# Retention's output product as block products: four tiles as two pairs, four tiles in the joined stage

## The chip, the cores and the metric

One core of one Trainium2 chip runs the kernel. The metric is the device time of one execution in microseconds, as the median of several runs. The core has TensorE (PE, matrix products), VectorE (DVE), ScalarE (ACT), GpSimd (POOL) and SyncE (SP, which here only issues loads). They run side by side and wait for each other by semaphores.

## The reference

The network is a chain of blocks on 512 latent and 256 context tokens of width 1024, all in float32. The place of the change is the end of the retention mixer in the first block's second layer: gated, normalised retention outputs of width 2048 are multiplied by w_out (2048 x 1024), then comes the residual sum with a norm, a second norm, and the first product of the convolutional feed-forward part.

```python
def retention_output(o, g, gn_g, w_out):
    ...
    on = ((o - mu) * lax.rsqrt(var + EPS)).reshape(B, N, RET_V_WIDTH) * gn_g.astype(jnp.float32)
    return (jax.nn.silu(g) * on.astype(g.dtype)) @ w_out
...
x = x + gate * rmsnorm(y, g);  h = modulate(rmsnorm(x, g'), shift, scale);  conv_ffn(h, ...)
```

The shifts, scales and gates (the modulation, "ada") are products of a conditioning vector with large matrices. They depend on nothing else and are computed in pieces beside other stages.

## The kernel before

Tensors lie feature-major: a tile is 128 features by all tokens. The program is a list of stages made in plan(). Each engine works through the stages in order, and after each stage drains and waits at a barrier (stage_met) for the other three. SP is not part of the barrier, so loads run ahead over stage ends.

**The ring.** Weights come through a ring of 8 places of 512 KB (k.ring, SLOTS = 8). Each load is a unit with a running number u and goes to place u % 8. SP issues the load of unit u only when the semaphore unit_used has reached u - 7, that is, when unit u - 8 has been used. PE raises unit_used behind the last matmul that reads a unit. PE waits for slot_loaded of a place before it reads it.

**Ada chunks.** ModSet holds one third of one layer's modulation. It is 16 units, in four chunks of 4 units. ModSet.chunk is eight cheap matmuls with two stationary columns (L292), which wait for all four units of the chunk, and for mod_sums_ready where the bank is also the bank of the turn. After the fourth chunk ACT copies four rows (take, L304), PE turns them by four transposes (turn, L313), and DVE finishes them (finish, L323 to L333).

**The output product before** is a ModLinear stage: five of the eight tiles of 128 output features, each 16 matmuls of 128x512 (L638), in two half tiles of 8. Behind each of the first eight half tiles stands one ada chunk; the last tile has none. The order of units is one weight unit, four ada units, one weight unit, and so on.

**The joined stage** (Seam) multiplies the other three tiles. It goes over the tokens in two parts of 256 (L808, 16 matmuls per tile and part). Meanwhile the norms run: a sum over the features at fixed places in PE's order (L779, L784), a root on ACT, multiplications on DVE, a shift on ACT (L838). It then multiplies the first four tiles of ffn_in1 for the two token parts ("head"), each of which needs its part's norms. For the finished tiles of the stage before, DVE squares and sums at the start (L896 to L899); for its own tiles ACT squares and POOL adds (L882).

**BlockLinear** (and its child PlainBlocks) is the other form of such a product, used before for several stages. Two output tiles are computed as a pair with seven block products in place of eight (a Strassen scheme). Output rows, features and tokens are each halved. DVE makes sums of the weight blocks (sum_up, L1479 to L1484, four operations per slot), and once per stage differences of the right operand (Halves.differ, L1094, four per chunk group). PE computes P1, P2, P6, P7, P5, P3, P4, in this order (L1415, 128x256 each where only latent tokens count). DVE adds the products into the output (L1543). Features are taken in groups of four blocks; one pair with one group is a slot m, with self.nc groups per pair. A slot loads two units, then those of its ada chunks. PE takes a slot's seven products and then its chunks. P1 and P2 read the first unit only. P6 needs two of DVE's sums. P4 raises unit_used by two. Where a set's four chunks are complete, the turn stands after P2 of the next slot, or, if there is none, at the stage's end.

Of the kernel before, what the change touches and what calls it, by code (L numbers as in the profile page):

```python
# [27 lines left out]
P = 128  # L28
D = 1024
KD = D // P  # L30
T = 512
# [18 lines left out]
LAT, CTX = (0, T), (T, L)  # L50
# [136 lines left out]
class Stage:  # L187
    def sync(self, sp): pass
    def tensor(self, pe): pass
    def vector(self, dve): pass  # L190
# [757 lines left out]
class Head:  # L948
# [8 lines left out]
    def tiles(self, p):  # L957
        return list(range(self.n))
# [369 lines left out]
class BlockLinear(Stage):  # L1328
# [39 lines left out]
    def source(self, t, q):  # L1368

        if self.kt == KD:  # L1370
            return self.w[t + self.t0], UC
        c0, cn = self.chunks[q]
        return self.w[t].rearrange("p (h x) -> p h x", h=2)[:, :, c0 * P:(c0 + cn) * P], 2 * cn * P

    def out(self, p):
# [143 lines left out]
    def vector(self, dve):  # L1519
        k, hw = self.k, self.hw  # L1520
        if self.halves.fresh(self):
            self.halves.differ(dve, lambda: self.sum_up(dve, 0))
        else:
            self.sum_up(dve, 0)
        for p in range(self.n):
            for m in range(p * self.nc, (p + 1) * self.nc - 1):
                self.sum_up(dve, m + 1)
            self.use(dve, p - 1)
            for m in range(p * self.nc, (p + 1) * self.nc):
                self.finish_rows(dve, m)  # L1530
            self.restore(dve, p, 0)
            a, b = self.out(p)
            a0, a1, b0, b1 = a[:, 0:hw], a[:, hw:2 * hw], b[:, 0:hw], b[:, hw:2 * hw]
            last = self.product + 6 * ((p + 1) * self.nc - 1)

            def ready(n):
                dve.wait_ge(k.sig("product_ready").sem, last + n)

            def added(n):
                dve.wait_ge(k.sig("block_added").sem, self.added + 7 * p + n)  # L1540

            def add(out, bank, part):
                dve.tensor_tensor(out, k.ps[:, bank, 0:hw], part, ALU.add).then_inc(k.sig("block_added").sem, 1)  # L1543

            dve.wait_ge(k.sig("first_copied").sem, self.copied + p + 1)
            ready(3)
            add(a1, self.P6, a0)
            added(1)
            add(a0, self.P2, a0)
            ready(4)  # L1550
            add(b1, self.P7, a1)
            self.restore(dve, p, 1)
            ready(5)
            added(3)
            add(a1, self.P5, a1)
            ready(6)
            added(4)
            add(a1, self.P3, a1)
            self.sum_up(dve, (p + 1) * self.nc)
            dve.wait_ge(k.sig("unit_used").sem, self.part_u[(p + 1) * self.nc - 1] + 2)  # L1560
            add(b0, self.P4, b1)
            added(6)
            add(b1, self.P5, b1)
            if self.norm is not None:
                self.norm.scale(dve, p)
        self.use(dve, self.n - 1)
        self.finish_rows(dve, self.n * self.nc)
# [2628 lines left out]
def plan(k, d, out):  # L4196

    F = k.free
    st = [Load(k, d)]
    add = st.append  # L4200

    sets = [[ModSet(k, l, t, d[f"ada{l}"]) for t in range(3)] for l in range(3)]
# [3 lines left out]
    tiles = lambda v: [v[:, t] for t in range(v.shape[1])]  # L4206
# [8 lines left out]
    both, latent = ((0, 256, 0), (256, 256, 0), (T, L, 1)), ((0, 256, 0), (256, 256, 0))  # L4215
    Yo, raw = k.at(F, KD, N), k.at(F + FT * N + 6 * N, 4, N)
# [12 lines left out]
    O = k.at(F, 16, T)  # L4229
    for half in range(2):  # L4230
        q, QK, V = F + 8192, k.at(F + 8192, 8, N), k.at(F + 8192 + 6144, NTT, 1024)
        spans = ((LAT,),) * 4 + ((LAT, CTX),) * 4
        if half == 1:
# [5 lines left out]
    add(load)  # L4239
    add(GatedBlocks(k, d["ret_g"], 16, Halves(k, k.H, 0, T // 2, F + 8192), F + 11264, O, O, ACT.Silu))  # L4240
    Yo = k.at(F + 8192, KD, T)
    add(ModLinear(k, d["ret_out"], O, sets[1][2:3] + sets[2][0:1], (1,) * 8 + (0, 0),
                  tiles(Yo)[0:5], kt=16, spans=(LAT,)))
    raw = k.at(F + FT * N + 6 * N, 4, T)
    add(Seam(k, d["ret_out"], O, Yo, 5, (1, 2), (1, 4, 3), latent, Head(k, d["ffn_in1"], 4, 2, tiles(raw)),
             F + 12288, kt=16))
    add(ConvLinear(k, d["ffn_in1"], 2 * FT - 4, hid, "cw1", "cb1", F + FT * N, spans=(LAT,), t0=4, head=tiles(raw)))
    add(ContextNorm(k, load, 2, 1, 0, F + FT * N))
    O, Y = k.at(F, KD, T), k.at(F + 4096, KD, T)
# [14 lines left out]
    raw = k.at(off + 8 * N, 2, N)  # L4264
# [5 lines left out]
    for g in range(4):  # L4270
# [9 lines left out]
                    sets=sets[2][1:2], counts=(1,) * 4))  # L4280
    add(PlainBlocks(k, d["w_bs"], 8, Halves(k, Y, 0, T // 2, F + 16384), F + 24576, YS))
    add(GatedBlocks(k, d["gates"], 8, hidden, F + 24576, YS, YS, ACT.Sigmoid, add=YA, t0=8,
                    sets=sets[2][2:3], counts=(1,) * 4))
    Yo = k.at(F, KD, T)
    m = MoeMemory(k, d["consts"][:, BCON["iota"][0]:BCON["iota"][0] + P + MAXB], F)
# [11 lines left out]
def build(nc, d, out, upto=None, dump=None):  # L4297
    with ExitStack() as ctx:
        k = Core(nc, ctx)
        stages = plan(k, d, out if dump is None else None)  # L4300
        if upto is not None:
            stages = stages[:upto]
# [189 lines left out]
```

## Time and profile before

| | us |
|---|---|
| median of 3 runs (4065.22 to 4068.37) | 4067.3 |
| the profiled execution | 4060.44 |
| its span | 4058.6 |
| PE busy | 3755.1 (93%) |
| DVE busy | 1764.4 (43%) |
| ACT busy | 844.7 (21%) |
| POOL busy | 900.7 (22%) |

Times in rows are microseconds from the span's start. A row of a timeline has start, length, engine, line, operation, operands and a count; where the engine was idle before it, the idle time and what ended it stand in brackets. PE is the matmul itself, PEld the weight load beside it. Consecutive rows overlap by a few hundredths, since ends of matmuls are modelled, so distances are best taken from start to start.

### The profile page before, as it was taken

The page shows a single profiled execution, that of the slowest core. Times are in us where ns is not written, and L with a number is a line of the kernel's source. Part 1 is how long each engine was busy: PE and PEld are TensorE (multiplying, and loading weights), DVE is VectorE, ACT ScalarE, POOL GpSimd, SP SyncE. Part 2 cuts the span into 40 slices and gives each one's busy share as a digit, 9 for nine tenths or more (in the row PEclk, how much of TensorE's full clock was granted, in tenths as well). Part 3 has the DMA queues.
Part 4 walks back from the last instruction along what each step waited for, and adds up shares of the span by engine and source line. Part 5 has one row for each costly group of instructions (what it writes and reads, how often), then busy time and mean ns, then how long its engine had stood idle before and what let it go on. Part 6 is the DMA issues. An engine that isn't in the chain of part 4 may idle for free. (4 is left out here: it accounts for less than half of the span.)

```text
span 4058.6 us, 41236 instructions
## 1 busy us (share of the span) xinstructions
PE 3755.1 (93%) x14920; PEld 2397.7 (59%) x14920; DVE 1764.4 (43%) x2884; ACT 844.7 (21%) x1784; POOL 900.7 (22%) x1261
## 2 busy tenths in 40 slices
PE   7988999999999898999989998999999979999994
PEld 3545755555675457577878746656577754444442
DVE  4233475562453345137663546455565441111115
ACT  1124310000122111020010415444410221111111
POOL 1024132210010010004410024200000125555555
PEclk9989999999999999999999999899999979999996
DMA  6211111124221111522222208511123338999985
GB/s 226 83 68 62 57 52 52 62 73 173 91 66 42 50 42 63 199 81 73 83 89 93 68 31 324 231 36 37 47 104 145 114 116 348 405 388 395 384 348 199
DMA packets 137225, 568.19 MB, mean 140 GB/s; under 512 B 20974, under 2 KB 30190, under 8 KB 120448
## 3 DMA queue, kind: packets, MB, share of 16 engines
q0 software_dynamic: 56400, 314.29, 19.6%
q1 hardware_dynamic: 80544, 251.51, 17.6%
q8 instruction: 91, 1.49, 0.1%
q10 hardware_dynamic: 144, 0.52, 0.0%
q14 instruction: 46, 0.38, 0.0%
HBM read 534.58 MB, written 82.84 MB: 152 GB/s over the span
## 5 line engine op out<-in xcount | busy, mean ns | idle before, releaser
L1415 PE MATMUL ps<-arena 128*128 128x256 f32 (+1 forms) x2828 | 744.5, 424 | 40.9 <-DVEq L4311 21.4
L1415 PEld LDWEIGHTS ps<-arena 128*128 128x128 f32 x2828 | 542.8, 193 | 247.7 <-DVEq L4311 24.7
L1177 PE MATMUL ps<-arena 128*128 128x384 f32 (+1 forms) x2240 | 610.0, 435 | 12.8 <-DVE arena L1291 9.9
L1177 PEld LDWEIGHTS ps<-arena 128*128 128x128 f32 x2240 | 426.4, 191 | 196.2 <-DVE arena L1291 11.8
L808 PE MATMUL ps<-arena 128*128 128x256 f32 x2088 | 460.6, 381 | 15.2 <-ACT arena L838 10.5
L808 PEld LDWEIGHTS ps<-arena 128*128 128x128 f32 x2088 | 398.0, 191 | 74.8 <-issue 11.2
L3926 PE MATMUL ps<-arena 128*64 128x512 f32 (+1 forms) x1152 | 384.9, 599 | 14.1 <-DMA arena<-w_gate_up,arena 12.3
L3926 PEld LDWEIGHTS ps<-arena 128*64 128x64 f32 (+1 forms) x1152 | 147.5, 164 | 213.7 <-issue 211.3
L1543 DVE TENSOR_TENSOR arena<-ps,arena 128x256 f32<-128x256 f32 (+1 forms) x280 | 130.8, 468 | 252.5 <-PE ps L1415 249.7
L1739 PE MATMUL ps<-arena 128*128 128x512 f32 x504 | 220.6, 599 | 15.2 <-DVEq L4311 12.3
L882 POOL TENSOR_TENSOR arena<-arena 128x256 f32<-128x256 f32 x43 | 42.1, 980 | 791.7 <-ACT arena L868 725.3
L1291 DVE TENSOR_TENSOR arena<-ps,arena 128x384 f32<-128x384 f32 (+1 forms) x280 | 132.8, 489 | 158.5 <-PE ps L1177 154.7
L3941 PE MATMUL ps<-arena 128*64 128x512 f32 (+1 forms) x576 | 195.5, 595 | 0.9 <-DVE arena L4049 0.9
L4035 DVE TENSOR_TENSOR arena<-ps,arena 128x256 f32<-128x256 f32 x54 | 22.9, 425 | 383.2 <-ACT arena L3982 358.6
L1739 PEld LDWEIGHTS ps<-arena 128*128 128x128 f32 x504 | 96.4, 192 | 138.4 <-issue 123.9
L3001 PE MATMUL ps<-arena 128*128 128x512 f32 (+1 forms) x448 | 156.2, 506 | 1.9 <-DMA arena<-xbc 1.9
L1246 POOL TENSOR_TENSOR arena<-arena 128x512 f32<-128x512 f32 x40 | 54.3, 1356 | 434.3 <-DMA arena<-ffn_in 358.1
L1221 ACT ACTIVATE arena<-arena 128x768 f32<-128x768 f32 (+1 forms) x44 | 32.5, 739 | 500.9 <-DVE arena L1270 500.9
L3001 PEld LDWEIGHTS ps<-arena 128*128 128x128 f32 x448 | 85.3, 192 | 72.3 <-issue 64.1
L3941 PEld LDWEIGHTS ps<-arena 128*64 128x64 f32 (+1 forms) x576 | 70.7, 163 | 87.5 <-issue 86.4
L4042 DVE COPY arena<-ps 128x512 f32<-128x512 f32 x54 | 37.3, 691 | 190.5 <-PE ps L3941 190.5
L2206 POOL DMA_DIRECT2D arena<-consts x4 | 2.2, 562 | 481.9 <-DVEq L4311 393.0
(424 smaller groups left out, 4864.1 us busy)
## 6 DMA issues: line engine op xcount, KB each, us to landing
arena<-ada SPq DMA_DIRECT2D x144, 512.0 KB, 4.7
y_rows<-arena POOLq DMA_DIRECT2D x12, 4096.0 KB, 67.3
arena<-ffn_in SPq DMA_DIRECT2D x88, 512.0 KB, 3.6
arena<-ffn_out SPq DMA_DIRECT2D x32, 512.0 KB, 5.6
arena<-ret_qk SPq DMA_DIRECT2D x16, 512.0 KB, 4.0
arena<-ret_v SPq DMA_DIRECT2D x16, 512.0 KB, 3.5
arena<-ret_g SPq DMA_DIRECT2D x16, 512.0 KB, 4.5
arena<-ret_out SPq DMA_DIRECT2D x16, 512.0 KB, 5.3
```

Source lines behind the costliest of these rows:

```text
L808: mm = pe.matmul(k.ps[:, n % 4, 0:w], lhsT=k.ring[:, u % SLOTS, (c % 8) * P:(c % 8 + 1) * P], rhs=x[:, c, o:o + w], start=c == 0, stop=c = ...
L882: pool.tensor_tensor(acc, acc, self.sq[:, n % 4, :], ALU.add).then_inc(k.sig("tail_added").sem, 1)
L1177: mm = pe.matmul(k.ps[:, bank, 0:hw], lhsT=a[:, c * P:(c + 1) * P], rhs=b[:, c, :], start=c == 0, stop=c == 3)
L1246: pool.tensor_tensor(s1, a21, a22, ALU.add).then_inc(k.sig("weights_summed").sem, 1)
L1291: dve.tensor_tensor(out, k.ps[:, bank, 0:hw], part, ALU.add).then_inc(k.sig("block_added").sem, 1)
L1415: mm = pe.matmul(k.ps[:, bank, 0:hw], lhsT=a[:, c * P:(c + 1) * P], rhs=b[:, c0 + c, :], start=q == 0 and c == 0, stop=q == self.nc - 1 an ...
L1543: dve.tensor_tensor(out, k.ps[:, bank, 0:hw], part, ALU.add).then_inc(k.sig("block_added").sem, 1)
L1739: mm = pe.matmul(out, lhsT=a[:, c, :], rhs=b[c], start=c == 0, stop=c == 3)
L3001: mm = pe.matmul(self.out(n, s, w), lhsT=k.ring[:, u % SLOTS, c * P:(c + 1) * P], rhs=k.H[:, c, o:o + w], start=c == 0, stop=c == KD - 1)
L3926: mm = pe.matmul(k.ps[lo:hi, self.BANK[j], :], lhsT=m.xT[:, j, c, lo:hi], rhs=m.WG[slot][:, c, :], start=c == 0, stop=c == KD - 1)
L3941: mm = pe.matmul(k.ps[lo:hi, 4 + half, :], lhsT=m.hT[:, j, f * P + lo:f * P + hi], rhs=m.WD[slot][:, f, half * T:(half + 1) * T], start=f ...
L4042: dve.tensor_copy(m.y[:, j, T:2 * T], k.ps[:, 5, :]).then_inc(k.sig("y_taken1").sem, 1)
```

## The change

The ModLinear stage becomes a PlainBlocks stage: four tiles as two pairs, in two chunk groups each (kt = 16, so eight feature blocks per half, in groups of four). That is four slots of 28 matmuls of 128x256. All eight ada chunks stand in it, two behind each slot. The joined stage gets four tiles in place of three. The weight loads of the block stage take, for each of the tile's two stored halves, 512 of 1024 columns. For all stages with more than one chunk group (this one, ffn_out0, ffn_out1), DVE now finishes a modulation set ahead of the weight sums of the next slot in place of behind all sums of the pair.

```diff
@@ BlockLinear.source
         c0, cn = self.chunks[q]
+        if self.kt == 2 * KD:
+            return self.w[2 * t:2 * t + 2, :, c0 * P:(c0 + cn) * P].rearrange("h p x -> p h x"), 2 * cn * P
@@ BlockLinear.vector
         for p in range(self.n):
             for m in range(p * self.nc, (p + 1) * self.nc - 1):
+                self.finish_rows(dve, m)
                 self.sum_up(dve, m + 1)
             self.use(dve, p - 1)
-            for m in range(p * self.nc, (p + 1) * self.nc):
-                self.finish_rows(dve, m)
+            self.finish_rows(dve, (p + 1) * self.nc - 1)
@@ plan
-    add(ModLinear(k, d["ret_out"], O, sets[1][2:3] + sets[2][0:1], (1,) * 8 + (0, 0),
-                  tiles(Yo)[0:5], kt=16, spans=(LAT,)))
+    add(PlainBlocks(k, d["ret_out"], 4, Halves(k, O, 0, T // 2, F + 12288, kt=16, keep=True), F + 20480, Yo, kt=16,
+                    sets=sets[1][2:3] + sets[2][0:1], counts=(2,) * 4))
-    add(Seam(k, d["ret_out"], O, Yo, 5, (1, 2), (1, 4, 3), latent, Head(k, d["ffn_in1"], 4, 2, tiles(raw)),
+    add(Seam(k, d["ret_out"], O, Yo, 4, (1, 2), (1, 4, 3), latent, Head(k, d["ffn_in1"], 4, 2, tiles(raw)),
```

PE's order over the two stages, before: the end of the output product's stage (L638 are plain matmuls, L292 chunks, L313 a turn) and the joined stage (L808, with the two sums L779 and L784).

```order
L638 MATMUL ps<-arena 128x512 x8
L313 MATMUL ps<-arena 128x128 x4
L638 MATMUL ps<-arena 128x512 x8
L808 MATMUL ps<-arena 128x256 x53
L779 MATMUL ps<-arena 128x256
L808 MATMUL ps<-arena 128x256 x28
L784 MATMUL ps<-arena 128x256
L808 MATMUL ps<-arena 128x256 x20
```

The same engine and place in the changed kernel, from the third slot on (L1417 are block products; line numbers are two higher than before):

```order
L1417 MATMUL ps<-arena 128x256 x8
L313 MATMUL ps<-arena 128x128 x4
L1417 MATMUL ps<-arena 128x256 x20
L292 MATMUL ps<-arena 2x512 x16
L1417 MATMUL ps<-arena 128x256 x28
L292 MATMUL ps<-arena 2x512 x16
L313 MATMUL ps<-arena 128x128 x4
L808 MATMUL ps<-arena 128x256 x69
L779 MATMUL ps<-arena 128x256
L808 MATMUL ps<-arena 128x256 x28
L784 MATMUL ps<-arena 128x256
L808 MATMUL ps<-arena 128x256 x36
```

Chunks now stand two in a row, the second turn stands last in its stage, and the joined stage has 16 more matmuls in each of its tail parts. SP's order of loads over the same place, before (ret_out are the output product's weights, ada the modulation's):

```order
L621 DMA arena<-ret_out 128x1024
L621 DMA arena<-ada 128x1024 x4
L621 DMA arena<-ret_out 128x1024 x2
L765 DMA arena<-ret_out 128x1024 x6
L765 DMA arena<-ffn_in 128x1024 x4
```

and in the changed kernel:

```order
L1400 DMA arena<-ret_out 128x2x512 x2
L1404 DMA arena<-ada 128x1024 x8
L765 DMA arena<-ret_out 128x1024 x8
L765 DMA arena<-ffn_in 128x1024 x4
L1161 DMA arena<-ffn_in 128x1024 x4
```

A step of the ring was one weight unit and four ada units; it is now two and eight.

## Rows read from the trace of the kernel before

**Rows 1.** The page: its head and the first engine of part 1.
```profile
span 4058.6 us, 41236 instructions
PE 3755.1 (93%) x14920; PEld 2397.7 (59%) x14920; DVE 1764.4 (43%) x2884; ACT 844.7 (21%) x1784; POOL 900.7 (22%) x1261
```
**Rows 2.** Timeline of PE, the output product's stage and the joined stage.
```profile
1656.69 8.84 PE L638 MATMUL ps<-arena 128*128 128x512 f32 x16 [3.38 <-DVEq L4311]
...
1667.29 7.15 PE L638 MATMUL ps<-arena 128*128 128x512 f32 x16
...
1745.20 23.14 PE L808 MATMUL ps<-arena 128*128 128x256 f32 x106 [0.72 <-ACTq L4311]
...
1768.62 12.25 PE L808 MATMUL ps<-arena 128*128 128x256 f32 x56
1780.70 0.59 PE L784 MATMUL ps<-arena 128*128 128x256 f32 x2
...
1807.31 15.74 PE L808 MATMUL ps<-arena 128*128 128x256 f32 x64 [4.53 <-ACT arena L838]
```
**Rows 3.** Timeline of PE, the gate stage of the second block.
```profile
3000.24 15.11 PE L1415 MATMUL ps<-arena 128*128 128x256 f32 x56 [5.56 <-DVEq L4311]
3015.28 1.90 PE L292 MATMUL ps<-arena 128*2 128x512 f32 x16
3017.10 12.38 PE L1415 MATMUL ps<-arena 128*128 128x256 f32 x56
3029.41 1.90 PE L292 MATMUL ps<-arena 128*2 128x512 f32 x16
3031.24 12.38 PE L1415 MATMUL ps<-arena 128*128 128x256 f32 x56
...
3057.68 1.90 PE L292 MATMUL ps<-arena 128*2 128x512 f32 x16
3062.06 0.66 PE L313 MATMUL ps<-arena 128*128 128x128 f32 x4 [2.48 <-ACT arena L304]
3063.38 50.37 PE L1415 MATMUL ps<-arena 128*128 128x256 f32 x224 [0.66 <-DVEq L4311]
```
**Rows 4.** Timeline of PE, hyb_out's stage, with two chunks in a row.
```profile
383.40 1.90 PE L292 MATMUL ps<-arena 128*2 128x512 f32 x16
387.11 1.90 PE L292 MATMUL ps<-arena 128*2 128x512 f32 x16 [1.81 <-DMA arena<-ada]
390.04 10.56 PE L638 MATMUL ps<-arena 128*128 128x512 f32 x32 [1.03 <-DMA arena<-hyb_out]
400.53 1.90 PE L292 MATMUL ps<-arena 128*2 128x512 f32 x16
404.91 3.53 PE L292 MATMUL ps<-arena 128*2 128x512 f32 x16 [2.48 <-DMA arena<-ada]
```
**Rows 5.** Timeline of SP's queue (load issues) over the same stretch.
```profile
383.50 0.33 SPq L621 DMA_DIRECT2D arena<-ada  x1
385.35 0.33 SPq L621 DMA_DIRECT2D arena<-hyb_out  x1
```
**Rows 6.** The loads of ret_g between 1560 and 1660: issue ns, then landing.
```profile
L1398 SPq DMA_DIRECT2D arena<-ret_g x8: 328/380/432, 1568.6 to 1605.3; - x8
...
DMA to landing us min/median/max: 3.5/4.0/4.5
```
**Rows 7.** The loads of ffn_out between 890 and 1060: landing.
```profile
DMA to landing us min/median/max: 3.9/6.8/8.0
```
**Rows 8.** Stretches: length, busy time of each engine, granted clock, DMA share, GB/s.
```profile
404.00:409.00 5.00, 4.09 (x18) 0.83 (x19) 0.00 (x0) 0.48 (x1) 0.00 (x0) 0.66 0.99 365
```
**Rows 9.** Timeline of all engines at the gate stage's start: DVE's rows.
```profile
3000.28 2.49 DVE L1094 TENSOR_TENSOR arena<-arena 128x1024 f32<-128x1024 f32 x2
3002.68 0.69 DVE L1479 TENSOR_TENSOR arena<-arena 128x512 f32<-128x512 f32 x1
```
**Rows 10.** Timeline of PE in ffn_out0: the chunk behind the first finish.
```profile
991.80 1.90 PE L292 MATMUL ps<-arena 128*2 128x512 f32 x16
```

## The prediction

> **What bounds the kernel now.** I read the page first: span 4058.6 us [rows 1], PE busy for 93% of it, so the time is PE's work plus the gaps between it. Then PE's own timeline over the two stages that the change touches [rows 2]. There a 128x512 float32 matmul of the program shows as two records, so "x16" is eight matmuls. The reader is to see that the output product's stage has almost no idle time: from its first matmul at 1656.69 to the first of the joined stage at 1745.20 are 88.5 us, made of 80 plain matmuls (7.15 us for eight once the clock is up, 8.84 for the first eight after an idle of 3.38), eight ada chunks and two turns. The joined stage has one real gap, 4.53 us before the second head part. So here the time is what PE is given to do, and anything that makes PE wait is added whole. Last I looked for stages that already do what the new one will: the gate stage of the second block, with block products and ada chunks [rows 3], and the one place before this in which two ada chunks stand in a row [rows 4, 5].
>
> **What PE loses and gains.** Removed: the tile whose product moves, and the difference between four plain tiles and two pairs. Four plain tiles are 64 matmuls of 512 columns, or 128 of 256; two pairs by 7 products are 4 slots (2 pairs x 2 chunk groups) x 28 = 112 of 256. A slot costs 12.31 us (3029.41 less 3017.10 [rows 3]). The first slot of a stage costs 15.04 (3015.28 less 3000.24), because P6 waits for the differences of the right operand and the clock is low after the idle before it; the stage of before starts after a like idle. An ada chunk costs 1.83 (3031.24 less 3029.41 [rows 3]). A turn inside the stage is about 0.5 (0.66 as a record [rows 3], partly overlapped).
> Without any new wait: 15.04 + 3 x 12.31 + 8 x 1.83 + 0.5 = 67.1 us.
>
> **What stands at the end.** Before, two plain half tiles lie behind the last chunk and hide the ACT copies of its sums and the turn. Now nothing does: PE must wait for ACT, turn, and DVE must finish before the stage barrier. The gate stage ends just so: its last chunk starts at 3057.68 and the next stage at 3063.38, 5.70 us, of which the chunk is 1.83; that leaves 3.9 us (idle 2.48, turn, 0.66 for the barrier [rows 3]). 67.1 + 3.9 = 71.0 us, and this would be 17.5 less than 88.5.
>
> **What the joined stage gets.** One more tile in each of two parts, 32 matmuls of 128x256. 28 of them take 12.08 us there (1780.70 less 1768.62 [rows 2]), so 32 take 13.8 us. Nothing hides them, since PE is not idle in the tail phases. The gap of 4.53 us follows the norm chain of the second part, which starts only behind that part's last tile and has the same 32 head matmuls as cover; it stays. DVE has four tiles to square in place of five, off the path. Up to here the change is worth 13.8 - 17.5 = -3.7 us: the arithmetic saved is 16 matmuls of 256 columns, about 7 us, and the start and the tail of a block stage take half of it back.
>
> **The new wait: ten units in a ring of eight.** A slot now loads two weight units, four for chunk c0 and four for chunk c1, in this order. A load may be issued only when the unit eight places before it is used. So the last two units of c1 are asked for when P4, the last product of the slot, is done, and c1 is needed 1.83 us later, behind c0. Before, a weight unit and four ada units made five to a step, and the ring held the next step too; PE did not wait there [rows 2]. The hyb_out stage has nine units to a step (one weight unit, eight ada), and there the last one comes too late: SP issues it at 383.50, PE starts c1 at 387.11 after an idle of 1.81, and the second time, 400.53, c1 starts at 404.91 after 2.48 [rows 4, 5]. That is one unit, 3.6 to 4.4 us after the release. Here it is two. Pairs issued into idle queues, those of ret_g, land in 3.5 to 4.5 us each [rows 6], and the second is issued up to 0.43 us after the first, so the pair is in after about 4.9 us. c1 starts 5.0 us after P4's end in place of 1.83: 3.1 us of idle, in each of the four slots.
> Behind c1 stands P1 of the next slot. Its weight unit is asked for at c0's end, 1.9 us after P4. In hyb_out the like unit was issued at 385.35 and PE started on it at 390.04, 4.7 us later, with one ada unit ahead of it; ffn_out, with the same rows of half the length and ada units around it, had 3.9 to 8.0 us, median 6.8 [rows 7]. I take 5.5 to 6.0, between these, so P1 could start 7.4 to 7.9 us after P4's end. c1 itself ends at 6.9 at the full clock. If the clock has fallen to 1.2 GHz, c1 takes 3.5 us and ends at 8.5. Both are seen: after 1.81 us of idle c1 took 1.90, after 2.48 it took 3.53, with a mean granted clock of 0.66 in those microseconds [rows 4, 8]. My idle is longer than either, so I hold the low clock for the likelier.
> Without the wait P1 would start 3.66 after P4 (two chunks). So each of the first three slots loses 3.7 to 4.8 us, and the fourth, where no P1 follows, 3.1 to 4.8. I take 4.4 for each of three and 4.1 for the last, 17.3 us. Bounds: below, the 2.9 that hyb_out lost with one unit (390.04 less 383.4 less 3.7) in all four, 11.6; above, a pair that lands a microsecond later and the second weight unit later still, so that P6 waits for DVE's sums (0.69 us each [rows 9]), 5.9 in each, 23.6.
>
> **A rule weighed.** The rows give 4.9 us for the pair. The Trainium skill, DMA: Bandwidth & Descriptors, section Anatomy of one DMA, fits a fixed part of about 2.0 us and the bytes at 436 GB/s (for the GpSimd path); for two units of 512 KB this is an estimate of 4.4 us, and the four waits would be 2 us shorter together. This case's rows are longer: the shortest landing of one such unit in them is 3.5 us [rows 6], where the fit gives 3.2.
>
> **DVE.** The stage's eight differences (1.24 us each, 2.49 a pair [rows 9]) and one set of sums (four of 0.69) are 12.7 us from the stage's start, and the next sums can't start before the first slot's P3, which ends four matmuls of 0.44 us before the slot does, 13.3 us in, so the second chunk group's differences are hidden. The other edit, DVE finishing a modulation set ahead of the sums of the next slot, matters in ffn_out0 and here: a chunk on bank 7 waits for that finish. In ffn_out0 PE has no idle time before that chunk [rows 10], so nothing is to be gained there. Here the finish in slot 2 comes after P2 and the turn, some 8 us before the chunk that needs it: nothing.
>
> **The sum.** New stage 71.0 + 17.3 = 88.3 us, against 88.5 before; joined stage +13.8; in all +13.6 us. The profiled execution took 4060.44 us and would take 4074.0; against the median of 4067.3 the forecast is 4080.9 us. What the products save is spent on waits for the ring, and the moved tile is paid on top.
>
> **Rivals.** (1) The wait is shorter: both units land in the shortest time seen, 3.5 us after each issue [rows 6], 3.9 after P4; c1 idles 2.1, the clock stays up, P1 finds its unit. 4 x 2.1 = 8.4, so -3.7 + 8.4 = +4.7, 4072.0. For it: half of ret_g's loads are at 4.0 or less. Against it: hyb_out's single unit took longer once. Chance 0.10. (By the Trainium skill's fit, page and section as above, an estimate, the sum would be +11.6, between this and the forecast.) (2) No wait at all, the other side: SP's loads are ahead and the change does what its count of products says, -3.7, 4063.6; it decides where the loss per slot is under 3.0 us (then the sum is within 8.1 us of before). Against it is the ring's count, ten units on eight places, which no order of landing can mend. Chance 0.03. (3) The wait is longer: weight units in rows of half the length share the queue with four ada units, P6 waits for the sums, and the low clock reaches into the joined stage (1.7 us, as 8.84 against 7.15 [rows 2]): -3.7 + 23.6 + 1.7 = +21.6, 4088.9. ffn_out's median of 6.8 speaks for it, the smaller number of ada units ahead here against. Chance 0.12. The forecast itself, +10 to +17, holds 0.75.
>
> **How the numbers follow.** Range 4074 to 4088: from the lower bound of 11.6 (+7.9, 4075.2) less the spread of the runs, to just short of rival 3's end. It leaves out rival 2, most of rival 1 and the tip of rival 3. About 0.2% (8.1 us) is what a measurement can tell. Faster by more than that: 0.01, since even without waits only 3.7 us are gained. Within: 0.03 + 0.10 of rivals 2 and 1. Slower: 0.86.
>
> **What would show it.** In the trace of after: four gaps of 2.5 to 4 us before the second chunk of each slot, released by the DMA of ada; chunks of some 3.5 us behind them; a tail gap near 2.5 us before the last turn, released by ACT; 69 + 28 + 36 + 26 + 33 matmuls in the joined stage and its gap of about 4.5 us in place; the new stage 85 to 92 us from its first matmul to the joined stage. If the second chunks follow the first ones at 1.83 us, the ring step is wrong and rival 2 holds. If the joined stage grows by less than 13 us, something there was waiting that I took for work.

## The result, and the profile after

| | before | changed |
|---|---|---|
| median, us (7 runs each) | 4065.77 | 4083.63 |
| lowest to highest | 4064.18 to 4071.12 | 4076.49 to 4094.86 |
| profiled execution | 4060.44 | 4083.63 |
| its span | 4058.6 | 4081.8 |

The ratio of the times is 1.0044, with a 95% interval from 1.0031 to 1.0056: the changed kernel is 13 to 23 us slower. The forecast was 4080.9 in a range of 4074 to 4088.

This is PE's timeline of the changed kernel over the same two stages as [rows 2]; an "x16" of L292 is one ada chunk, an "x56" of L1417 one slot.

```profile
1659.12 14.07 PE L1417 MATMUL ps<-arena 128*128 128x256 f32 x56 [3.38 <-DVEq L4313]
1673.11 1.90 PE L292 MATMUL ps<-arena 128*2 128x512 f32 x16
1678.15 1.90 PE L292 MATMUL ps<-arena 128*2 128x512 f32 x16 [3.14 <-DMA arena<-ada]
1680.59 12.38 PE L1417 MATMUL ps<-arena 128*128 128x256 f32 x56 [0.54 <-DMA arena<-ret_out]
1692.89 1.90 PE L292 MATMUL ps<-arena 128*2 128x512 f32 x16
1697.97 3.29 PE L292 MATMUL ps<-arena 128*2 128x512 f32 x16 [3.17 <-DMA arena<-ada]
1701.19 3.72 PE L1417 MATMUL ps<-arena 128*128 128x256 f32 x16
...
1713.93 1.90 PE L292 MATMUL ps<-arena 128*2 128x512 f32 x16
1718.95 3.59 PE L292 MATMUL ps<-arena 128*2 128x512 f32 x16 [3.12 <-DMA arena<-ada]
1722.47 13.47 PE L1417 MATMUL ps<-arena 128*128 128x256 f32 x56
1735.87 1.90 PE L292 MATMUL ps<-arena 128*2 128x512 f32 x16
1740.92 2.80 PE L292 MATMUL ps<-arena 128*2 128x512 f32 x16 [3.15 <-DMA arena<-ada]
1746.17 1.11 PE L313 MATMUL ps<-arena 128*128 128x128 f32 x4 [2.45 <-ACT arena L304]
1747.94 32.05 PE L808 MATMUL ps<-arena 128*128 128x256 f32 x138 [0.66 <-DVEq L4313]
...
1825.56 16.50 PE L808 MATMUL ps<-arena 128*128 128x256 f32 x64 [4.53 <-ACT arena L838]
1842.57 3.72 PE L1177 MATMUL ps<-arena 128*128 128x256 f32 x16 [0.51 <-ACTq L4313]
```

The reader sees four gaps of 3.12 to 3.17 us before the second chunk of each slot, all ended by the DMA of ada; three of the four chunks behind them are long (2.80 to 3.59 in place of 1.90); and a gap of 2.45 before the last turn. The page has PE at 3766.5 us busy in a span of 4081.8, 11.4 more than in [rows 1]; where that lies, the busy times of the two stages tell. First the kernel before, its output stage and its joined stage, then the changed kernel's (the columns are length, busy time of PE, PEld, DVE, ACT and POOL, granted clock, DMA share, GB/s).

```profile
1656.69:1745.20 88.51, 87.79 (x296) 33.43 (x297) 1.18 (x11) 7.61 (x13) 0.00 (x0) 0.98 0.71 247
1745.20:1823.56 78.36, 73.28 (x328) 62.95 (x329) 34.45 (x44) 23.19 (x57) 5.28 (x6) 0.98 0.15 47
```

```profile
1659.12:1747.94 88.82, 72.59 (x360) 47.95 (x360) 26.75 (x48) 5.38 (x10) 0.00 (x0) 0.89 0.62 228
1747.94:1842.57 94.63, 89.59 (x392) 77.15 (x393) 33.08 (x42) 24.51 (x61) 6.74 (x8) 0.94 0.18 57
```

PE is busy for 162.2 us of the two stages where it was busy for 161.1. The matmuls are 16 of 256 columns fewer (112 + 32 of 256 in place of 80 of 512), 6.9 us, which the lower granted clock (0.89 and 0.94 in place of 0.98) has eaten. In the output stage PE now idles for 16.2 us, before 0.7. The other 10 us of PE's busy time lie outside these stages, on as many matmul records as before: 5.6 of them ahead of ffn_out0 and 3.9 between the end of ffn_out1 and the last joined stage.

SP's queue, as [rows 5] for hyb_out, shows when the late units are asked for, DVE's row when the second weight unit was in, and SP's list of waits what kept the ada loads back (total us, times and longest between 1655 and 1750):

```profile
1673.21 0.80 SPq L1404 DMA_DIRECT2D arena<-ada  x2
1675.07 0.89 SPq L1400 DMA_DIRECT2D arena<-ret_out  x2
1681.97 0.69 DVE L1481 TENSOR_TENSOR arena<-arena 128x512 f32<-128x512 f32 x1 [10.61 <-DMA arena<-ret_out]
SPq L1404 <- PE ps L1417: 61.6, 5, 16.6
```

The two ada units are issued 0.1 us after the first chunk's start, that is at P4's end, and their chunk starts at 1678.15, 4.9 us later. The weight unit asked for at 1675.07 is used at 1680.59. The transfers themselves are not what is slow: in the 7 us before the first slot's chunks (1666 to 1673) the DMA share is 0.01, since SP waits for PE's block products (L1417), and the kernel before moved more (247 GB/s against 228 in this stage) without a gap.

From start to start, the output stage lasts 88.82 us (1747.94 less 1659.12) against 88.51 before, and the joined stage 94.63 (1842.57 less 1747.94) against 78.36. For the stage ahead (ret_g), PE's first product of it stands at 1556.50, 102.62 us before the output stage, against 102.70 before. The three stages together are 16.5 us longer, which is what the medians differ by (17.9) within their spread. The spans of the two profiled executions differ by 23.2. Of the other 6.7 us, 2.7 lie ahead of ffn_out0 and 3.6 between ffn_out1 and the last joined stage, where nothing was changed; of the two stages that only the second edit reaches, ffn_out0 is 0.2 us shorter and ffn_out1 0.25 us longer. Why these other stages took longer is not shown.

### The profile page after: what moved, and what is told of

Its sections match the earlier page's. It is cut to its first block and busy times, and to the rows that moved or that the text cites. A ratio compares the mean times of both kernels' runs of the same rounds, so it can differ in the third digit from the quotient of the medians.

```text
span 4081.8 us, 41553 instructions
## 1 busy us (share of the span) xinstructions
PE 3766.5 (92%) x15048; PEld 2433.3 (60%) x15048; DVE 1789.4 (44%) x2920; ACT 844.6 (21%) x1785; POOL 906.8 (22%) x1263
## 5 line engine op out<-in xcount | busy, mean ns | idle before, releaser
L1417 PE MATMUL ps<-arena 128*128 128x256 f32 (+1 forms) x3052 | 800.4, 424 | 44.7 <-DVEq L4313 24.7
L1417 PEld LDWEIGHTS ps<-arena 128*128 128x128 f32 x3052 | 588.7, 194 | 264.3 <-DVEq L4313 28.5
L1177 PEld LDWEIGHTS ps<-arena 128*128 128x128 f32 x2240 | 426.9, 191 | 195.8 <-DVE arena L1291 11.1
L808 PE MATMUL ps<-arena 128*128 128x256 f32 x2152 | 477.2, 383 | 15.2 <-ACT arena L838 10.5
L808 PEld LDWEIGHTS ps<-arena 128*128 128x128 f32 x2152 | 412.1, 192 | 76.8 <-issue 11.2
L3928 PE MATMUL ps<-arena 128*64 128x512 f32 (+1 forms) x1152 | 385.0, 599 | 13.3 <-DMA arena<-w_gate_up,arena 11.5
L1741 PEld LDWEIGHTS ps<-arena 128*128 128x128 f32 x504 | 96.5, 192 | 138.7 <-issue 124.4
L3003 PEld LDWEIGHTS ps<-arena 128*128 128x128 f32 x448 | 85.4, 192 | 72.5 <-issue 64.4
L1094 DVE TENSOR_TENSOR arena<-arena 128x1024 f32<-128x1024 f32 (+3 forms) x64 | 94.4, 1491 | 55.4 <-ACTq L4313 43.4
```

Source lines behind the costliest of these rows:

```text
L808: mm = pe.matmul(k.ps[:, n % 4, 0:w], lhsT=k.ring[:, u % SLOTS, (c % 8) * P:(c % 8 + 1) * P], rhs=x[:, c, o:o + w], start=c == 0, stop=c = ...
L1094: dve.tensor_tensor(out[:, at], x[:, at], y[:, at], ALU.subtract).then_inc(k.sig("halves_made").sem, 1)
L1177: mm = pe.matmul(k.ps[:, bank, 0:hw], lhsT=a[:, c * P:(c + 1) * P], rhs=b[:, c, :], start=c == 0, stop=c == 3)
L1417: mm = pe.matmul(k.ps[:, bank, 0:hw], lhsT=a[:, c * P:(c + 1) * P], rhs=b[:, c0 + c, :], start=q == 0 and c == 0, stop=q == self.nc - 1 an ...
L1741: mm = pe.matmul(out, lhsT=a[:, c, :], rhs=b[c], start=c == 0, stop=c == 3)
L3003: mm = pe.matmul(self.out(n, s, w), lhsT=k.ring[:, u % SLOTS, c * P:(c + 1) * P], rhs=k.H[:, c, o:o + w], start=c == 0, stop=c == KD - 1)
```

## The experiments

Each ratio is of medians, against runs of the kernel before that were made together with it. Since single runs of one kernel spread by 15 us and more, the distances in the traces, each of one profiled execution, are the sharper measure: ret_g, where it was not touched, took 102.1 to 102.7 us in six kernels. They are taken from start to start on PE: "ret_g" from its first product to the output stage, "output" from there to the joined stage, "joined" from there to the first matmul of the stage behind.

| kernel | ratio to before, 95% | ret_g | output | joined | sum less before's |
|---|---|---|---|---|---|
| before | | 102.70 | 88.51 | 78.36 | 0 |
| changed | 1.0044 [1.0031, 1.0056] | 102.62 | 88.82 | 94.63 | +16.5 |
| e1, chunks in ret_g | 0.9981 [0.9972, 0.9991] | 119.19 | 51.42 | 91.62 | -7.3 |
| e2, plain, chunks in ret_g | 0.9998 [0.9989, 1.0007] | 119.23 | 71.49 | 78.27 | -0.6 |
| e3, four plain tiles | 1.0003 [0.9994, 1.0013] | 102.62 | 77.71 | 92.37 | +3.1 |
| e4, one chunk a slot | 0.9992 [0.9983, 1.0001] | 111.07 | 61.98 | 95.21 | -1.3 |
| e6, six tiles, chunks in ret_g | 0.9997 [0.9988, 1.0006] | 119.67 | 75.65 | 71.32 | -2.9 |
| e7, two double slots | 1.0001 [0.9991, 1.0010] | 111.09 | 68.59 | 92.42 | +2.5 |
| e8, second edit only | 1.0002 [0.9993, 1.0011] | 102.11 | 88.52 | 78.25 | -0.7 |
| e9, eight units a slot | 0.9916 [0.9903, 0.9929], see below | 102.20 | 70.47 | 92.37 | -4.5 |
| e10, nine units a slot | 1.0003 [0.9993, 1.0013] | 102.21 | 77.45 | 92.29 | +2.4 |

**The theory and its rival.** Theory: the block form saves its matmuls, but the ring makes PE wait for c1 in each slot. Rival: the block form, or the longer joined stage, or two chunks in a row, is dear in itself.

**The ring's count alone (e9, e10).** PE's matmuls and their order stay as in the changed kernel; only the number of units that the second chunk of a slot loads is lowered, to two and to three. Half (in e10 a quarter) of those chunks' weights are left out, so these kernels compute other modulation values. Of the edit, with thin = 2 in e9 and 3 in e10:

```diff
+    thin = 4
+    def width(self, c):
+        return self.thin if c % 2 else 4
...
-        for j in range(4):
+        m = self.width(n)
+        for j in range(m):
...
-                               rhs=k.ring[:, (u + j) % SLOTS, h * T:(h + 1) * T], start=c == 0, stop=c == KD - 1)
-        mm.then_inc(k.sig("unit_used").sem, 4)
+                               rhs=k.ring[:, (u + j % m) % SLOTS, h * T:(h + 1) * T], start=c == 0, stop=c == KD - 1)
+        mm.then_inc(k.sig("unit_used").sem, m)
...
+    sets[1][2].thin = sets[2][0].thin = 2
```

> The changed kernel with the same matmuls in the same order on PE, but the second ada chunk of each slot reads only two units of weights, each twice, and only two are loaded: half of those chunks' weights are left out, so these modulation values are not the reference's. A slot's step in the ring is then eight units, which fit. Ring theory: no gap before the second chunk; the next slot's first weight unit is now asked for at P4's end, 3.66 us before it is needed, and lands in 3.5 to 4.2, so at most 0.6 us per slot; the late turn stays. Output stage 71 to 73 us in place of 88.8, joined stage 92 to 95; against the kernel before -2 to +1 us, against the changed kernel some -16. Rival (what holds up the second chunk is something else of two chunks in a row, such as the bank or PE's own queue): the gaps of 3.1 us stay, stage 88.

PE's timeline of e9; the two chunks of a slot now stand as one row, x32:

```profile
1657.83 14.07 PE L1423 MATMUL ps<-arena 128*128 128x256 f32 x56 [3.38 <-DVEq L4320]
1671.83 3.61 PE L298 MATMUL ps<-arena 128*2 128x512 f32 x32
1675.69 12.38 PE L1423 MATMUL ps<-arena 128*128 128x256 f32 x56 [0.25 <-DMA arena<-ret_out]
...
1728.30 30.05 PE L814 MATMUL ps<-arena 128*128 128x256 f32 x138 [0.66 <-DVEq L4320]
```

No gap before a second chunk is left, and the output stage lasts 70.47 us, 18.3 less than in the changed kernel. The forecast's sum "without the new wait" was 71.0. What is left are waits of 0.25 to 0.38 us for the next slot's weight unit. Against the kernel before the three stages are 4.5 us shorter, outside the -2 to +1 that was expected. The whole run is not comparable (median 4032.4): the expert stage had 544 matmul records of its second product in place of 576, as the router's choices hang on the modulation values. Only the stage distances are used. In e10 the expert stage had 576 records, as before.

> The same with three units for the second chunk of each slot (a quarter of those chunks' weights left out): nine units to a step, one more than the ring has. Ring theory: the second chunk starts when one load issued at P4's end lands, 3.6 to 4.3 us after it as in hyb_out, so gaps of 1.8 to 2.5 us, and mostly no fall of the clock. Loss per slot 2 to 3 us, output stage 79 to 83 us, against the kernel before +5 to +9 us, between the run with eight units and the changed kernel. Rival (the length of the gap does not depend on how many units are late, since they land together): gaps of 3.1 us as with ten units, +12 or more.

```profile
1669.97 1.90 PE L298 MATMUL ps<-arena 128*2 128x512 f32 x16
1673.67 1.90 PE L298 MATMUL ps<-arena 128*2 128x512 f32 x16 [1.80 <-DMA arena<-ada]
1675.50 12.38 PE L1423 MATMUL ps<-arena 128*128 128x256 f32 x56
```

With one unit late the gaps are 1.78 to 1.97 us, no chunk is long, and the output stage lasts 77.45 us, 1.5 under what was expected; against the kernel before the traces give +2.4 us where +5 to +9 was expected. Eight, nine and ten units in the ring of eight give 70.5, 77.5 and 88.8 us: 1.75 us per slot for the first unit too many and 2.8 for the second, which also brings the low clock. The rival "two chunks in a row are slow in themselves" falls, and so does "all late units land together".

**Half the dose (e7)**: chunks (2, 2, 0, 0) in the output stage, the other set in ret_g's first four slots.

```diff
-    add(GatedBlocks(k, d["ret_g"], 16, Halves(k, k.H, 0, T // 2, F + 8192), F + 11264, O, O, ACT.Silu))
+    add(GatedBlocks(k, d["ret_g"], 16, Halves(k, k.H, 0, T // 2, F + 8192), F + 11264, O, O, ACT.Silu,
+                    sets=sets[1][2:3], counts=(1,) * 4 + (0,) * 4))
...
-                    sets=sets[1][2:3] + sets[2][0:1], counts=(2,) * 4))
+                    sets=sets[2][0:1], counts=(2, 2, 0, 0)))
```

> The changed kernel with one set's chunks two and two behind the first two slots and none behind the last two; the other set's chunks in the first four slots of ret_g. Half the dose of the wait. Ring theory: two gaps of 3.1 us before the second chunk, each with its chunk of 1.9 to 3.6 us, none elsewhere, no late turn. Output stage 15.0 + 12.3 + 2 x 12.1 + 4 x 1.83 + 0.5 + 2 x 4.4 = 68.2 us, ret_g +8.7, against the kernel before 68.2 + 8.7 - 88.5 + 13.8 = +2.2 us, 4068. Rival (the gaps come from DMA traffic of four double slots in a row, not from the ring's count): smaller gaps than 2 us in the first slot, where the queues are idle, 4062.

```profile
1681.91 1.90 PE L292 MATMUL ps<-arena 128*2 128x512 f32 x16
1686.87 2.98 PE L292 MATMUL ps<-arena 128*2 128x512 f32 x16 [3.06 <-DMA arena<-ada]
1689.82 12.92 PE L1417 MATMUL ps<-arena 128*128 128x256 f32 x56
1702.67 1.90 PE L292 MATMUL ps<-arena 128*2 128x512 f32 x16
1707.64 3.26 PE L292 MATMUL ps<-arena 128*2 128x512 f32 x16 [3.07 <-DMA arena<-ada]
```

The output stage lasts 68.59 us against 68.2 expected. The first double slot, ahead of which the queues are idle (DMA share 0.00 from 1675.0 to 1681.8), has the same gap as the second (3.06 and 3.07), so the gap is not made by the traffic of four such slots.

**One chunk a slot (e4)**: as e7, but counts (1, 1, 1, 1) in the output stage.

> The changed kernel with one ada chunk in each of its four slots in place of two; the other set's four chunks stand in the first four slots of ret_g. Six units a slot fit the ring of eight. Ring theory: no gap before a chunk; the late turn stays (about 3.9 us at the end, idle 2.5 of it). Output stage 15.0 + 3 x 12.3 + 4 x 1.83 + 3.9 = 63.2 us, ret_g longer by 4 x 1.83 + 0.9 + 0.5 = 8.7; against the kernel before 63.2 + 8.7 - 88.5 + 13.8 = -2.8 us, 4063. Rival (chunks in block slots stall whatever their number): a gap of 3 us before each of the four chunks, 4070 or more.

No gap before a chunk is left, and the output stage lasts 61.98 us (expected 63.2). The end of it is of interest, and so is the start of the joined stage:

```profile
1721.31 1.90 PE L292 MATMUL ps<-arena 128*2 128x512 f32 x16
1725.68 1.11 PE L313 MATMUL ps<-arena 128*128 128x128 f32 x4 [2.47 <-ACT arena L304]
1727.45 32.44 PE L808 MATMUL ps<-arena 128*128 128x256 f32 x138 [0.66 <-DVEq L4314]
1759.72 0.59 PE L779 MATMUL ps<-arena 128*128 128x256 f32 x2
```

The late turn is slow (1.11 us, where 0.66 is seen elsewhere), and the first 69 matmuls of the joined stage need 32.27 us to L779. In e1, e3 and e7, whose output stages end without it, they need 29.89; but so they do in e9 and e10, which end with it at the full clock. With a last head part of 16.69 us this makes the joined stage 95.21 us long, and the sum -1.3 where -2.8 was expected.

**All chunks in ret_g (e1)**, one behind each of its eight slots.

```diff
-    add(GatedBlocks(k, d["ret_g"], 16, Halves(k, k.H, 0, T // 2, F + 8192), F + 11264, O, O, ACT.Silu))
+    add(GatedBlocks(k, d["ret_g"], 16, Halves(k, k.H, 0, T // 2, F + 8192), F + 11264, O, O, ACT.Silu,
+                    sets=sets[1][2:3] + sets[2][0:1], counts=(1,) * 8))
...
-    add(PlainBlocks(k, d["ret_out"], 4, Halves(k, O, 0, T // 2, F + 12288, kt=16, keep=True), F + 20480, Yo, kt=16,
-                    sets=sets[1][2:3] + sets[2][0:1], counts=(2,) * 4))
+    add(PlainBlocks(k, d["ret_out"], 4, Halves(k, O, 0, T // 2, F + 12288, kt=16, keep=True), F + 20480, Yo, kt=16))
```

> The changed kernel with all eight ada chunks moved out of the output product's stage into the stage before it (ret_g, block products in eight slots, one chunk each). The output product then loads only its eight weight units. Ring theory (the change is slow because two chunks and two weight units, ten units a slot, do not fit the ring of eight): the four gaps of 3.1 us, the long chunks behind them and the late turn are gone. Output stage 15.0 + 3 x 12.1 = 51.3 us in place of 88.8 in the changed kernel, ret_g longer by 8 x 1.83 + 8 x 0.2 + 0.5 = 17 us and some 0.5 at its end, joined stage 13.8 longer than in the kernel before. Sum against the kernel before: 51.3 + 17.5 - 88.5 + 13.8 = -5.9 us, some 4060. Rival (the block form or the longer joined stage is itself dear, or some wait elsewhere grew): still 10 us or more above the kernel before, 4076 or more, without any gap before a chunk.

```profile
1669.10 1.90 PE L292 MATMUL ps<-arena 128*2 128x512 f32 x16
1673.48 0.66 PE L313 MATMUL ps<-arena 128*128 128x128 f32 x4 [2.48 <-ACT arena L304]
1674.80 50.40 PE L1417 MATMUL ps<-arena 128*128 128x256 f32 x224 [0.66 <-DVEq L4313]
1726.22 30.05 PE L808 MATMUL ps<-arena 128*128 128x256 f32 x138 [1.02 <-DVEq L4313]
1756.11 0.59 PE L779 MATMUL ps<-arena 128*128 128x256 f32 x2
```

The output stage is one unbroken row of 51.42 us. The median is 4063.83 us against 4070.18 for the kernel before (12 and 35 runs), 0.2% less. Against the changed kernel it is 0.6% less, by the two ratios to the kernel before (0.9981 and 1.0044); the two were not run together.

**The control (e2)**: the kernel before, its eight chunks moved into ret_g in the same way, plain tiles.

> The kernel before with its eight ada chunks moved into ret_g, nothing else changed: the control for moving the chunks. PE has the same matmuls. Ring theory: nothing waits in either place, so the output stage is 14.6 + 1.0 shorter (about 73 us), ret_g 17 us longer, in all +1 to +2 us against the kernel before, 4067. Rival (chunks in ret_g are cheaper or dearer than in the plain stage, so that the gain of the kernel with block products and chunks in ret_g would be owed to the place of the chunks): more than 4 us off the kernel before.

No difference can be measured, and the trace says -0.6 us (+1 to +2 was expected). So the place of the chunks is worth nothing to the plain form, and e1's gain over it (4063.83 against 4069.77 us in medians run together, 6.7 us in the traces: 71.49 less 51.42 in the output stage, 91.62 less 78.27 given back in the joined one) is that of the block form with the fourth tile moved.

**Only the tile moved (e3)**: four plain tiles, four in the joined stage.

```diff
-    add(ModLinear(k, d["ret_out"], O, sets[1][2:3] + sets[2][0:1], (1,) * 8 + (0, 0),
-                  tiles(Yo)[0:5], kt=16, spans=(LAT,)))
+    add(ModLinear(k, d["ret_out"], O, sets[1][2:3] + sets[2][0:1], (1, 1, 1, 2, 1, 1, 1, 0),
+                  tiles(Yo)[0:4], kt=16, spans=(LAT,)))
```

> The kernel before with only the fifth tile moved: four plain tiles in the output product's stage, four in the joined stage. The eight ada chunks stay, one behind each half tile but the fourth, which has two, and the last, which has none. Theory: the moved tile costs in the joined stage what it saved in the plain one. Plain stage 14.2 us less and 2 to 4 us more at the double chunk (nine units in the ring of eight, as in hyb_out), joined stage +13.3 from its first matmul to the next stage, as in the run with all chunks in ret_g (91.6 against 78.4 us). In all +1 to +3 us against the kernel before, 4067 to 4069. Rival (the joined stage got 16.3 us longer in the changed kernel because a fourth tile brings a wait of its own): the joined stage near 94.6 us and +5 us or more.

The joined stage lasts 92.37 us, +14.0, not 94.6: the fourth tile brings no wait of its own. In the plain stage the one double chunk shows the same gap (1.91 us, and 1.20 before the next tile) with nine units.

**Six tiles (e6)**: e1 with three pairs, and two tiles in the joined stage.

> The run with all chunks in ret_g, with six tiles as three pairs and two tiles in the joined stage. Two more slots, +24.2 us; the joined stage loses two tiles, 2 x 13.3 = -26.5, but the norm chain of its first part has then 32 matmuls as cover in place of 64, so a second gap of some 4.5 us opens behind the tail phase, as before the second head part today, and one of 1.8 behind POOL's sum. Sum against the run with four tiles: -2.3 + 4.5 to 6.3 = +2 to +4 us; against the kernel before -5 to -2 us, some 4062. Rival (the chain is short enough for 32 matmuls): no second gap, 4057, the best kernel of the study.

```profile
1784.38 0.59 PE L808 MATMUL ps<-arena 128*128 128x256 f32 x2
1789.78 4.30 PE L808 MATMUL ps<-arena 128*128 128x256 f32 x10 [4.80 <-ACT arena L838]
...
1811.14 15.52 PE L808 MATMUL ps<-arena 128*128 128x256 f32 x64 [4.53 <-ACT arena L838]
```

A second gap of 4.80 us opens, as expected: the 32 matmuls of the second token part do not cover the norm chain of the first; the 48 of the kernel before do, and so do the 64 of the changed one. POOL's gap of 1.8 did not come. The trace gives -2.9 us against before, the median no measurable difference.

**Only the second edit (e8)**: DVE's finish ahead of the next sums, in the kernel before.

> The kernel before with only the second edit: DVE finishes a modulation set ahead of the next slot's weight sums. Theory: ffn_out0 is the only stage that it moves anything in, and PE had no idle time there, so nothing: within 1 us of the kernel before. Rival (the finish held up a chunk or the weight sums): PE's distance from the first chunk of ffn_out0 to the joined stage behind it changes by more than 1 us.

Ratio 1.0002 [0.9993, 1.0011]. In ffn_out0, the only stage it reaches there, the way from the first chunk to the joined stage is 149.50 us in both kernels (915.47 to 1064.97 before; 918.02 to 1067.52 here). In the changed kernel the edit has another part, which is read from the code and which no run here tests: with the old order, DVE's sums of the fourth slot would stand ahead of the finish of the first set; they wait for a weight load that SP may issue only when the third slot's first chunk is used; and that chunk waits for the finish. Each would wait for the other.

## Why the prediction was right, point by point

- **Products and chunks: right.** The four slots' products with the turn took 52.4 us (13.99, 12.30, 12.74, 13.40 from start to start) against 15.04 + 3 x 12.31 + 0.5 = 52.5. This is two errors that cancel: the first slot was 1.05 shorter than the gate stage's, the last 1.1 longer, since the clock was low at its start. The eight chunks, counted at 1.83, are the 14.6 of the sum.
- **The ring: right, and shown** by the doses of e9, e10 and e7 and by its absence in e4. The gap was forecast at 3.1 us and is 3.12 to 3.17. The next slot's P1 was forecast 7.4 to 7.9 us after P4, or 8.5 with the low clock; it came after 7.48, 8.30 and 8.54. The losses are 3.8, 4.6, 4.9 and 4.5 (the last from 1747.94 less 1735.87, less 3.66 for the chunks and 3.9 for the tail), 17.8 us against 17.3.
- **The rule weighed.** By the Trainium skill, DMA: Bandwidth & Descriptors, Anatomy of one DMA, the pair would have landed 4.4 us after its release (an estimate from its fit for the GpSimd path). The trace has the chunk start 4.9 us after the issue, so this case's own rows, which gave 4.9, were the better price.
- **The late turn: nearly right in its own place** (3.87 in e1's ret_g, where the forecast has 3.9; in the changed kernel the turn itself took 1.11 in place of 0.66), **but its price behind it was left to a rival.** The joined stage grew by 16.3 us, and the step put it at 13.8. With the clock up it grows by 13.3 to 14.0 (e1 against e2, e3 against before), so the price of the tile was right. Of the rest, 2.0 us are the low clock at the start: the first 69 matmuls took 31.89 us in the changed kernel (to L779 at 1779.83) against 29.89 in e1. This is the 1.7 us of rival 3, counted there only as a tip of the range. It belonged in the sum with a chance: of the four kernels whose output stage ends with the late turn, it came in two (the changed one and e4) and not in e9 and e10. The last head part took 16.50 us against 15.74 before, but behind the same gap of 4.5 us it took from 15.49 (e1) to 16.69 (e4) in the other kernels, so this part is not the change's.
- **The gap before the second head part: right**, 4.53 us in both kernels, and in e1.
- **DVE: right.** Its second chunk group's differences delayed nothing that shows: the first slot was shorter than the gate stage's.
- **The finish edit: right in time (e8), incomplete in purpose.** "Nothing" is what it costs and gains; that the stage depends on it was not seen.
- **The sum.** +13.6 us forecast, +16.5 in the traces, +17.9 in the medians. Of the 2.9 us between the first two, 2.5 is the joined stage.
- **The rivals.** (1) and (2), shorter waits or none, fall with the four gaps; the size of (2)'s kernel, without any wait, is confirmed by e9: -4.5 us in the traces where it was put at -3.7. Of (3), the low clock at the start of the joined stage came, as said; its longer loss per slot (5.9 us) did not: the largest was 4.9, and no slot shows a wait for DVE's sums. The chunks "of some 3.5 us" came in two of four slots (3.29 and 3.59; the others 1.90 and 2.80).

## What to carry to other kernels

Count the units of one step of a stage against the places of its ring before counting its matmuls: as long as the step fitted, the place of the side work made no measurable difference here (e2), and each unit too many cost every step (1.75 us for the first, 2.8 for the second here), since its load could start only when the step's products were done. A step that no longer fits may still be saved by giving its side loads to a neighbouring stage whose step has room; here that turned +0.44% into -0.19%. Where side work ends a stage, price not only its own tail but, with a chance, the first microseconds of the stage behind it at the low clock (2.0 and 2.4 us in two of four kernels here).

## What the runs showed of the hardware that was not expected

Whether the clock falls over a wait was not the same for the same wait. In the changed kernel a chunk behind 3.14 us of idle took 1.90 us, and the next three, behind 3.17, 3.12 and 3.15, took 3.29, 3.59 and 2.80. The same late turn, behind 2.45 to 2.48 us of idle, took 1.11 us in the changed kernel and in e4, and 0.66 in e1, e2, e6, e9 and e10. Stretches of 5 us from about the turn on (columns as above) show three outcomes. The changed kernel, at 1.2 GHz throughout:

```profile
1745.80:1750.80 5.00, 3.97 (x11) 3.03 (x12) 3.22 (x8) 0.32 (x1) 0.00 (x0) 0.50 0.99 387
```

e1 at the end of ret_g, at 1.2 GHz for part of it:

```profile
1673.30:1678.30 5.00, 4.16 (x13) 3.23 (x14) 3.90 (x8) 0.13 (x1) 0.00 (x0) 0.68 0.96 326
```

e10, at 2.4 GHz:

```profile
1731.90:1736.90 5.00, 4.13 (x20) 3.49 (x21) 3.81 (x9) 0.15 (x1) 0.00 (x0) 1.00 1.03 417
```

The rows show what the clock did and not why it differs; this stays open, and with it one to three microseconds in any sum of this kind. The spread of the runs is no sign of the change either: the kernel before, 4064 to 4071 in the first comparison, had 4062.7 to 4078.7 in the one with e1.
